# Norm borders of a two-layer decoder step: squares moved between the last down units, the first two units after a norm multiplied tile by tile, a third place for split weights

### Which function is being tuned?

```python
for l in range(2):
    h = _rmsnorm(x, g_mix[l])                  # x * rsqrt(mean(x*x) + eps) * g
    x = x + mixers(h @ w_in[l]) @ w_out[l]     # four token mixers, their states are outputs
    h = _rmsnorm(x, g_ffn[l])
    if l == 0: x = x + (silu(h @ wg) * (h @ wu)) @ wd        # dense FFN, d_ff 2816
    else:      x = x + top-2-of-8 experts of the same form   # d_ff 1408 each
y = _rmsnorm(x, g_final)
```

### What was edited?

- Seven of the eight squares of layer 1's first norm, and their sums, are put between the down units of the FFN's last group; squares use four buffers in place of two.
- After three norms (layer 0's, the FFN's, layer 1's) the first two units are multiplied together: each tile, as it comes, feeds both units, into two PSUM slots.
- The unit after them has a third place for its split weights, so its split does not wait for a unit to be done; in the FFN the split stands ahead of the wait for the unit.
- The FFN's loops on PE, ACT and DVE are unrolled (two groups).
- GpSimd's clearing of a buffer, and the 21 MB of zeros written to DRAM from it, wait for three more units.

```diff
+        THIRD = [None, (sb("third_hi", [P, KT * P], F32R, ffn), sb("third_lo", [P, KT * P], F32R, ffn))]
...
+        early = ExitStack()
+        sb("early_pad", [P, 4 * TOK], stack=early)
+        THIRD[0] = sb("early_hi", [P, KT * P], F32R, early), sb("early_lo", [P, KT * P], F32R, early)
...
-        def squares(n):
-            return TN
+        SQ4 = [cut(R0 + o, TOK) for o in (0, TOK, 5 * TOK, 6 * TOK)]
+        def square(k):
+            return SQ4[k % 4]
...
+        THIRD_OF = {UB[0] + 2: 0, UB[0] + ZU + OW + 2: 1, UB[1] + 2: 0}
+        def split_place(g, k):
+            if g in THIRD_OF:
+                hi, lo = THIRD[THIRD_OF[g]]
+                return hi[:, 0:k * P], lo[:, 0:k * P]
+            return Whi[:, g % SPLIT, 0:k * P], Wlo[:, g % SPLIT, 0:k * P]
...
-                    pool.wait_ge(sem["unit_done"], UB[0] + ZU + OW)
+                    pool.wait_ge(sem["unit_done"], UB[0] + ZU + OW + 3)
...
+            def first_two(g, banks, fresh):
+                split = [split_place(g + u, KT) for u in range(2)]
+                for k in range(KT):
+                    pe.wait_ge(sem["h_lo"], fresh + k + 1)
+                    for (whi, wlo), bank in zip(split, banks):
+                        for h in range(2):
+                            out, t = bank[:, h, :], slice(h * HALF, (h + 1) * HALF)
+                            w = slice(k * P, (k + 1) * P)
+                            mm(out, whi[:, w], Hhi[:, k, t], k == 0, False)
+                            mm(out, whi[:, w], Hlo[:, k, t], False, False)
+                            last = mm(out, wlo[:, w], Hhi[:, k, t], False, k == KT - 1)
+                        if k == KT - 1:
+                            inc(last, "unit_done")
...
                 g = UB[l] + p
+                if p < 2:
+                    if p == 0:
+                        pe.wait_ge(sem["w_lo"], g + 2)
+                        first_two(g, (slot(0), slot(1)), l * 24)
+                    return
                 pe.wait_ge(sem["w_lo"], g + 1)
-                inc(unit(g % SPLIT, slot(p % 2), KT, Hhi, Hlo, fresh=None if p else l * 24), "unit_done")
+                inc(unit(g, slot(p % 2), KT, Hhi, Hlo), "unit_done")
...
+                        if first and f == 0:
+                            pe.wait_ge(sem["w_lo"], base + 2)
+                            first_two(base, (slot(1), slot(2)), 16)
+                            continue
...
+            def split_at(g):
+                l = int(g >= UB[1])
+                k = kind_of(g - UB[l])
+                act.wait_ge(sem[f"w_raw{g % RAW}"], 16 * (g // RAW + 1))
+                if g >= SPLIT and g not in THIRD_OF:
                     act.wait_ge(sem["unit_done"], g - SPLIT + 1)
+                inc(act.activation(split_place(g, k)[0], Wraw[:, g % RAW, 0:k * P], ACT.Copy), "w_hi")
...
-                if k >= 2:
-                    act.wait_ge(sem["ssum_v"], n * (KT - 1) + k - 1)
-                ex(squares(n)[:, k % 2, :], X[:, k, :], ACT.Square, "sq_a")
+                if k >= 4:
+                    act.wait_ge(sem["ssum_v"], n * (KT - 1) + max(k - 4, 1))
+                ex(square(k), X[:, k, :], ACT.Square, "sq_a")
...
                 if n % 2 == 0:
-                    for k in range(KT):
+                    for k in range(KT - 1 if l else 0, KT):
                         sq(l, n, k)
...
                     for f in range(GF):
+                        split_next(2 * f)
                         act.wait_ge(sem["unit_done"], e * EU + (base + 2 * f + 1))
-                        split_next(2 * f)
...
                     for m in range(KT):
+                        if last and m:
+                            sq(1, 2, m - 1)
                         split_next(2 * GF + m)
...
                         tt(halves(X[:, m, :]), slot(DOWN_SLOT[m]), halves(X[:, m, :]), ALU.add, "down_v")
+                        if last and m:
+                            sq(2, m - 1)
                         split_next(2 * GF + m)
```

More of the change, by code:

```diff
@@ L160, in build @@
         AF = sb("act_f", [P, 2, TOK], stack=ffn)
+        THIRD = [None, (sb("third_hi", [P, KT * P], F32R, ffn), sb("third_lo", [P, KT * P], F32R, ffn))]
         ffn.close()
+        early = ExitStack()
+        sb("early_pad", [P, 4 * TOK], stack=early)
+        THIRD[0] = sb("early_hi", [P, KT * P], F32R, early), sb("early_lo", [P, KT * P], F32R, early)
+        early.close()
         experts = ExitStack()
@@ L225, in own @@
                 eng.wait_ge(sem[name], count[name])
-        def looped(before, times):
-            for name in count:
-                count[name] += (times - 1) * (count[name] - before[name])
         def W(eng, name, l, k=None):
@@ L636, in mm, with unit @@
                 return pe.matmul(out, lhsT, rhs, start=start, stop=stop, skip_group_check=True)
-            def unit(s, banks, k, hi, lo, last_tile=None, fresh=None, tiles=None):
+            def first_two(g, banks, fresh):
[11 more added lines that the diff above has]
+                            inc(last, "unit_done")
+            def unit(g, banks, k, hi, lo, last_tile=None, fresh=None, tiles=None):
+                whi, wlo = split_place(g, k)
                 for i in range(k):
@@ L648, in unit @@
                         w = slice(j * P, (j + 1) * P)
-                        mm(out, Whi[:, s, w], hi[:, j, t], i == 0, False)
-                        mm(out, Whi[:, s, w], lo[:, j, t], False, False)
-                        last = mm(out, Wlo[:, s, w], hi[:, j, t], False, i == k - 1)
+                        mm(out, whi[:, w], hi[:, j, t], i == 0, False)
+                        mm(out, whi[:, w], lo[:, j, t], False, False)
+                        last = mm(out, wlo[:, w], hi[:, j, t], False, i == k - 1)
                 return last
@@ L671, in o @@
                 pe.wait_ge(sem["w_lo"], g + 1)
-                inc(unit(g % SPLIT, slot(m % 2), OK1, Hhi, Hlo, fresh=None if m else l * 24 + 8, tiles=OTILES), "unit_done")
+                inc(unit(g, slot(m % 2), OK1, Hhi, Hlo, fresh=None if m else l * 24 + 8, tiles=OTILES), "unit_done")
             def o2(l, m):
@@ L1040, in group @@
                             s = slot((1 - f % 2) if j == 0 else (2 + f % 2))
-                            inc(unit((base + i) % SPLIT, s, KT, Hhi, Hlo, fresh=16 if first and i == 0 else None), "unit_done")
+                            inc(unit(e * EU + base + i, s, KT, Hhi, Hlo), "unit_done")
                     for m in range(KT):
@@ L1047, in group @@
                             pe.wait_ge(sem["down_v"], e * KT + (3, 4, 4, 4)[m - 4])
-                        inc(unit((base + 2 * GF + m) % SPLIT, slot(DOWN_SLOT[m]), GF, Ahi, Alo,
+                        inc(unit(e * EU + base + 2 * GF + m, slot(DOWN_SLOT[m]), GF, Ahi, Alo,
                                  e * GF + GF if m == 0 else None), "unit_done")
[L1051 to L1055, removed]
+                for e in range(DENSE):
+                    group(e, e == 0)
             router()
@@ L1155, in _ @@
         def _(act):
-            def split(g, k, s, raw, value):
-                act.wait_ge(sem[f"w_raw{raw}"], value)
-                if not isinstance(g, int) or g >= SPLIT:
-                    act.wait_ge(sem["unit_done"], g - SPLIT + 1)
[L1161 to L1166, removed]
+            def split_at(g):
[3 more added lines that the diff above has]
+                if g >= SPLIT and g not in THIRD_OF:
+                    act.wait_ge(sem["unit_done"], g - SPLIT + 1)
+                inc(act.activation(split_place(g, k)[0], Wraw[:, g % RAW, 0:k * P], ACT.Copy), "w_hi")
             def table(name):
@@ L1555, in split_next @@
                     def split_next(i):
[L1557 to L1562, removed]
+                        split_at(base + e * EU + i + 2)
                     for f in range(GF):
+                        split_next(2 * f)
                         act.wait_ge(sem["unit_done"], e * EU + (base + 2 * f + 1))
-                        split_next(2 * f)
                         ex(halves(SG[:, f % 2, :]), slot(1 - f % 2), ACT.Silu, "silu_g")
@@ L1571, in group @@
                     for m in range(KT):
+                        if last and m:
+                            sq(1, 2, m - 1)
                         split_next(2 * GF + m)
[L1574 to L1578, removed]
+                for e in range(DENSE):
+                    group(e, e == DENSE - 1)
             router()
@@ L1648, in _, with split_at @@
         def _(dve):
-            def split(g, k, s, raw):
+            def split_at(g):
+                l = int(g >= UB[1])
+                k = kind_of(g - UB[l])
+                hi, lo = split_place(g, k)
                 dve.wait_ge(sem["w_hi"], g + 1)
[L1652 to L1658, removed]
+                inc(dve.tensor_tensor(lo, Wraw[:, g % RAW, 0:k * P], hi.bitcast(F32), ALU.subtract), "w_lo")
             def tt(out, a, b, op, name="v_ord"):
@@ L1706, in sq @@
             def sq(n, k):
```

(6 more changed lines are left out.)

### What did one profiled run look like?

The page is one execution under the profiler, slowest core; times in us unless marked ns, Lnnn a source line. Parts: engine busy times, 40 slices in busy tenths (PEclk is TensorE's granted clock), DMA queues, the critical chain, the costliest instruction groups (busy, mean ns, idle before and its releaser), DMA issues.

```text
span 2063.6 us, 35394 instructions
## 1 busy us (share of the span) xinstructions
PE 1864.9 (90%) x14277; PEld 1777.1 (86%) x14277; DVE 1182.2 (57%) x1755; ACT 874.2 (42%) x1305; POOL 186.2 (9%) x226
## 2 busy tenths in 40 slices
PE   4999999997999999969999888959999999999973
PEld 4988987786999999969898777949999999999973
DVE  3765444565333233256744446558788788888772
ACT  5642133544221222166221336335556556556542
POOL 2022200002000000010311001000000000000020
PEclk9999998799999999989999989969999999999995
DMA  4211021116732233222111211237778778678673
GB/s 150 85 52 42 21 74 56 37 60 258 309 104 91 83 93 102 84 47 84 42 42 31 74 56 38 75 105 223 241 249 259 227 246 275 215 247 273 215 211 83
DMA packets 74993, 271.20 MB, mean 131 GB/s; under 512 B 13728, under 2 KB 16176, under 8 KB 72832
## 3 DMA queue, kind: packets, MB, share of 16 engines
q1 hardware_dynamic: 63328, 219.77, 33.9%
q0 software_dynamic: 11552, 49.81, 7.3%
HBM read 234.22 MB, written 35.32 MB: 131 GB/s over the span
## 4 chain that ended last, share of the span: by engine, by line
PE 74%; DVE 14%; ACT 6%; issue 4%; DMA 2%; POOL 1%; DVEq 0%; POOLq 0%; SPq 0%; ACTq 0%
PE ps L636 72%; DVE sb_w_lo L2310 4%; DVE sb_s L1661 2%; ACT sb_s L1173 2%; DVE sb_s L1669 1%; DVE sb_afg L2346 1%; ACT sb_w_hi L1161 1%; DVE sb_h_lo L1661 1%; DVE sb_w_lo L1652 1%; ACT L1173 1%; DMA sb_w_raw<-in_wd 1%; PE ps L1101 1%; DMA sb_rows<-rows_y,sb_token_slot 0%; PE ps L1091 0%; ACT sb_gb L1173 0%
## 5 line engine op out<-in xcount | busy, mean ns | idle before, releaser
L636 PE MATMUL ps<-sb_h_hi,sb_w_hi 128*128 128x260 f32 x1952 | 574.8, 294 | 35.4 <-DVE sb_h_lo L1661 23.7
L636 PE MATMUL ps<-sb_h_hi,sb_w_lo 128*128 128x260 f32 x1952 | 561.8, 288 | 0.0
L636 PE MATMUL ps<-sb_h_lo,sb_w_hi 128*128 128x260 f32 x1952 | 561.8, 288 | 0.0
L636 PEld LDWEIGHTS ps<-sb_h_hi,sb_w_hi 128*128 128x128 f32 x1952 | 379.0, 194 | 49.4 <-issue 26.1
L636 PE MATMUL ps<-sb_hg,sb_w_hi 128*128 128x320 f32 x1408 | 378.3, 353 | 15.2 <-DVE sb_w_lo L2310 8.3
L1161 ACT ACTIVATE sb_w_hi<-sb_w_raw 128x1024 fp32r<-128x1024 f32 (+2 forms) x144 | 153.8, 1070 | 554.6 <-PE ps L636 554.5
L1591 ACT ACTIVATE sb_w_hi<-sb_w_raw 128x1024 fp32r<-128x1024 f32 (+1 forms) x241 | 276.0, 1146 | 252.6 <-PE ps L636 235.9
L636 PEld LDWEIGHTS ps<-sb_h_lo,sb_w_hi 128*128 128x128 f32 x1952 | 379.6, 194 | 1.5 <-issue 1.2
L636 PEld LDWEIGHTS ps<-sb_h_hi,sb_w_lo 128*128 128x128 f32 x1952 | 379.1, 194 | 0.0
L1652 DVE TENSOR_TENSOR sb_w_lo<-sb_w_raw,sb_w_hi 128x1024 fp32r<-128x1024 f32 (+2 forms) x144 | 181.4, 1260 | 327.2 <-ACT sb_w_hi L1161 327.1
L636 PE MATMUL ps<-sb_hg,sb_w_lo 128*128 128x160 f32 x1408 | 331.6, 236 | 0.0
(11 more groups left out here) (267 smaller groups left out, 2357.6 us busy)
## 6 DMA issues: line engine op xcount, KB each, us to landing
sb_w_raw<-in_wgu SPq DMA_DIRECT2D x223, 512.0 KB, 4.1
sb_w_raw<-in_wd SPq DMA_DIRECT2D x80, 704.0 KB, 7.1
sb_w_raw<-in_wz SPq DMA_DIRECT2D x62, 512.0 KB, 3.6
rows_y<-sb_s POOLq DMA_DIRECT2D x16, 1280.0 KB, 30.5
sb_w_raw<-in_wo SPq DMA_DIRECT2D x16, 384.0 KB, 3.1
rows_y<-sb_x POOLq DMA_DIRECT2D x16, 320.0 KB, 5.5
sb_x<-in_xT SPq DMA_DIRECT2D x8, 260.0 KB, 5.2
rows_h<-sb_rows POOLq DMA_DIRECT2D x5, 416.0 KB, 4.9
```

The source lines that it names most:

```text
L636: return pe.matmul(out, lhsT, rhs, start=start, stop=stop, skip_group_check=True)
```

### How fast was the old version?

| what | value |
|---|---|
| time, median of 3 (lowest to highest) | 2060.65 us (2058.47 to 2064.51) |
| span of the profiled execution | 2063.6 us |
| PE busy | 1864.9 us (90%) |
| DVE busy | 1182.2 us (57%) |
| ACT busy | 874.2 us (42%) |
| POOL busy | 186.2 us (9%) |
| chain that ended last | PE 74%, DVE 14%, ACT 6%, issue 4%, DMA 2% |

### What happened to the run time?

Change in run time: -0.7%.

| | before | after |
|---|---|---|
| time, median (lowest to highest) | 2060.65 us (2058.47 to 2066.00, 5 runs) | 2048.24 us (2043.56 to 2054.34, 5 runs) |
| time of the profiled execution, and its span | span 2063.6 us | 2048.75 us, span 2047.1 us |
| PE busy | 1864.9 us (90%) | 1859.3 us (91%) |
| chain: PE / DVE / ACT | 74 / 14 / 6% | 77 / 11 / 5% |

The ratio of the times is 0.993, 95% interval [0.991, 0.995]: 12.4 us less by the medians. TensorE does the same 14277 matmuls; what went is time in which the chain lay on VectorE and ScalarE.

The account below looks back on a forecast made before the run. At the norm borders TensorE stands still while the chain runs through squares, VectorE sums, normalised tiles and the first unit's evacuation. Gains of 8.4 + 3.6 + 2.0 = 14 us gave 2047 us, range 2041 to 2055.

Parts of the forecast that it names:

- Layer 1's norm, forecast 8.4 us less: Layer 1's first norm: moved squares and two units by tile; ScalarE's next split near 903.7 instead of 912.15, 8.4 us gained.
- the 8.7 us forecast: Layer 1's norm: seven squares and sums move between down units, so the sum's matmul starts near 880.4, 8.7 us earlier.
- the forecast's own terms: Mixer borders: two units together need 13.6 us; unit 0's evacuations, 3.3 us, now follow both instead of running beside unit 1.
- The start, forecast 3.6 us less: Layer 0's start: four buffers, sums 0.75 instead of 1.46 us apart; 4.1 us less, minus 0.5 for evacuation: 3.6 us.
- that cost: Pauses before unit 2 might drop the clock again, up to 2.4 us each.
- The FFN's norm, forecast 2.0 us less: FFN's border: multiplying the first two units by tile gains 2 us, all of it won there.
- Half clock limits the pair: Two units by tile: the border begins at half clock, so 5 us hold only some 22 matmuls; 2 us gained.
- The strongest way to a slower end: Zero fill of 21 MB, some 20 us later, delays the FFN's weights; if late for half its time, near 2070 us.
- The border terms: Three changed norm borders: 8.4 us at layer 1, 3.6 at layer 0's start, 2.0 at the FFN; 14 us in sum.

### Why was the prediction right in its time, and where its terms were off?

**The main cause.** The gain (12.4 us by the medians) is the shorter way from X to the first normalised tile. On layer 1's norm, moving seven squares and sums between the FFN's last down units cut the stretch from the last down add to the sum's matmul from 11.82 to 3.11 us. At the kernel's start, four buffers with a looser wait let the squares run on without waiting for each sum, and the sum's matmul came at 16.17 in place of 19.61 us. With both undone and the rest of the change kept (the first two units multiplied tile by tile, the third place, the unrolled FFN, the later zero fill), the kernel took 2064.08 us, 1.0012 of the kernel before; with the two units by tile undone and both kept, it took 2051.12 us beside 2050.78 us for the whole change on the same chip. With only the squares put back behind the last down unit it took 2057.06 us, with only the two buffers and the old wait put back 2051.69. Whether the gain at the start needs four buffers or only the looser wait is not shown: the old wait held a square for one sum more than its buffer asked for, and two buffers with the looser wait were not run.

**Layer 1's norm, forecast 8.4 us less: 8.54 measured**, from two terms that were off in opposite directions. The squares gave 8.71 of the 8.7 us forecast. The forecast put all of it down to their move; but with four buffers and the squares still behind the last down unit that stretch was already 7.87 us (874.20 to 882.07), so some 3.9 us came from the buffers and their wait and 4.8 from the move. The sum's matmul ran at full clock (1.16 us) where it had run at half (2.12), which the forecast did not count. The two units by tile, the pair, cost more than forecast: ScalarE's next split stood 16.1 us after the first tile before (896.06 to 912.15), 16.6 were forecast (the forecast's own terms, 13.6 for the pair and 3.3 for the evacuations, give 16.9), and it was 17.25 (882.99 to 900.24).

**The start, forecast 3.6 us less: 3.4 at ScalarE's split (44.82 to 41.45), 2.1 further on.** Several sizes were off. The sums followed each other every 0.80 us, not 0.75, and X came 0.5 us later in this execution, so the sum's matmul came 3.4 us sooner, not 4.1. From the first tile to that split it took 0.1 us longer than before, where 0.5 were forecast for the evacuations. And the pause behind the pair, 3.2 us in which ScalarE empties unit 0's bank, was followed by a stretch with the clock at 0.67 in the mean. Without the pair the split stands at 41.44, the pause is gone, and the start is 1.3 us shorter (83.05 us). The forecast had named that cost as possible, up to 2.4 us, and left it out of the sum; the 1.3 us are what it took here (42.00 us for the next 336 matmuls in place of 40.71). In a second trace of the changed kernel the clock was 1.00 behind that pause, but the pair itself had taken 13.53 us in place of 12.69, and the start came to 84.11 us all the same.

**The FFN's norm, forecast 2.0 us less: 1.1 measured in the stage.** The mechanism is as forecast: from the first tile to the end of the FFN the pair saves 1.9 us, and without the pair the stage is 1.87 us longer. But in this execution the sum's matmul took 2.11 us at half clock where it had taken 1.35, 0.76 us lost. In the trace of the same kernel from a second chip it took 1.63, and the stage was 412.65 us, 1.97 below the trace before.

**Half clock limits the pair.** The forecast let the pair save only 2 us, as its first 5 us would run at half clock; at 0.118 us for each of its 96 matmuls it would have taken 11.3 us in place of the 15.6 that the forecast read for the two units before (the chain at layer 1's norm has 16.0, from 896.06 to 912.07). That step held: the first 5 us of the pair ran at 0.50 with 23 matmuls at the FFN's norm and 22 at layer 1's, where some 42 would have fitted at 0.118 us each, and at layer 1's norm the pair took 13.77 us where 13.6 were forecast. The Trainium skill, "TensorE: Matmul & The Clock Gate", section "What's actually happening", gives the array's clock two states, 1.2 and 2.4 GHz, and says that where it changes is run-variable. This case's traces agree: granted clocks of 0.50 and 1.00 stand in the rows, and the same pause of 3.2 us in layer 0 was followed by a mean of 0.67 in one execution of the changed kernel and by 1.00 in another.

**The strongest way to a slower end did not come about.** That was the zero fill, begun later and delaying the FFN's weights. The zeros' buffer was cleared 28.6 us later (511.55 in place of 482.91; some 20 were forecast), and the fill ran beside the FFN; TensorE was busy 367.80 of 367.80 us from 506 on. A median landing time that rose from 30.5 to 33.3 us for the fill's transfers cost nothing.

**What the sum hid.** The border terms came to 11.76 us against 14 forecast, and the time to 12.4 less. That the time of 2047 us was met so closely (2048.24) is in part luck: the terms at the start and at the FFN's norm were too large, and on a second chip the whole change took 0.995 of the kernel before, 11.1 us less by the medians.

### What carries over to other kernels?

Before overlapping more matmuls with a chain of small steps, shorten the chain: a reduction whose inputs come one by one belongs between the producers, with buffers, and waits no stricter than those buffers need, so that the maker of the terms does not wait for each sum (0.83 us a square here). Two units that fill the gaps of one also end together, so whatever used to run beside the second unit (here 3.3 us of evacuation) comes into the open; count that before you count the unit saved. Where an engine idles just before, cost the new work at the clock that the rows show there, not at the full one.

### What did the runs show that was not expected?

- The sum's four matmuls, started 3.1 us after the last down matmul's end in each case, took 1.16 us at layer 1's norm in both traces of the change (876.96 and 872.62) and with two buffers (878.42), but 2.02 and 2.00 us in the two traces without the pair (877.32 and 877.48). The code ahead of them at that border is the same; why the clock was still up with the pair by tile and not without it was not settled.
- Five traces hold the pair at layer 0's start and at layer 1's norm, ten pauses in all. Behind four of them the next 336 matmuls took 42.0 us, behind the other six 40.7. The four followed the quick pairs (12.41 to 12.76 us, 27 to 30 matmuls in their first 5 us), the six the slow ones (13.03 to 13.80 us, 23 to 25). Pair and 336 matmuls together took 54.4 to 54.7 us in the four cases and 53.7 to 54.5 in the six, so what a pair won by reaching full clock sooner it lost again behind its pause; why is not shown.
- All that lies outside the three stages took between 1474.66 and 1487.61 us in eight traces, a spread of 13 us and so more than the whole gain. Differences of a few us could only be read from matched pieces of the chains, or from kernels run beside each other on one chip.
